# Turning the inner values of five feed-forward groups by VectorE square blocks and copies instead of TensorE transposes

## What was changed

In groups 0 to 4 PE no longer transposes `val_rows`. DVE transposes each 32 x 32 block in place of PE's 128 x 128 pieces (`val_turn`), which leaves the blocks in the wrong quarter of the partitions. Sixteen copies of 32 partitions x 128 elements then carry them to `valT` in SBUF: eight on GpSimd, one after another, and eight on ACT behind the `val_high` of the next group. DVE multiplies from `valT` in place of bank 7. The last group of two tiles keeps PE's transposes. In group 0 the product with `hidden` is put ahead of the down weights' splits; two semaphores elsewhere are merged into others.

```diff
+BLOCKS = P // HROWS
+POOL_BLOCKS = 2
+            val_turned = sb(w, "val_turned", [P, BANK])
+            valT = sb(w, "valT", [P, GRP, P])
+        def val_block(t, b):
+            turned = val_turned[:].rearrange("p (f b r) -> p f b r", b=BLOCKS, r=HROWS)
+            return (valT[HROWS * b:HROWS * (b + 1), :, HROWS * t:HROWS * (t + 1)],
+                    turned[HROWS * t:HROWS * (t + 1), :, b, :])
...
 @@ gpsimd
+            def val_moves(g):
+                if g > 0:
+                    pool.wait_ge(s["inner_done"], g)
+                else:
+                    pool.wait_ge(s["x1_squared"], KT // 2)
+                pool.wait_ge(s["val_turns"], g + 1)
+                for t in range(POOL_BLOCKS):
+                    for b in range(BLOCKS):
+                        at = (g * POOL_BLOCKS + t) * BLOCKS + b
+                        if at > 0:
+                            pool.wait_ge(s["valT_moved"], at)
+                        dst, src = val_block(t, b)
+                        nc.gpsimd.tensor_copy(dst, src).then_inc(s["valT_moved"], 1)
+            for g in range(NG - 1):
+                val_moves(g)
...
 @@ tensor
             for g in range(NG - 1):
-                if g > 0:
-                    val_transposes(g)
                 if g + 1 < NG - 1:
                     gate_pair(2 * g + 2)
-                if g == 0:
-                    val_transposes(0)
                 val(g + 1)
...
-                        val_transposes(NG - 1)
+                        last_val_transposes()
...
 @@ scalar
+            def val_moves(g):
+                act.wait_ge(s["val_turns"], g + 1)
+                if g > 0:
+                    act.wait_ge(s["inner_done"], g)
+                for t in range(POOL_BLOCKS, BLOCKS):
+                    for b in range(BLOCKS):
+                        dst, src = val_block(t, b)
+                        A(dst, src, ACT.Copy).then_inc(s["valT_carried"], 1)
...
             val_high(1)
+            val_moves(0)
             for g in range(NG - 2):
                 if g > 0:
                     inner_high(g)
-                for f in group_tiles(g):
+                    first = 0
+                else:
+                    down_high(0)
+                    inner_high(0)
+                    first = 1
+                for f in group_tiles(g)[first:]:
                     down_high(f)
-                if g == 0:
-                    inner_high(g)
                 gelu(2 * g + 2)
                 val_out(g + 1)
                 val_high(g + 2)
+                val_moves(g + 1)
                 gelu(2 * g + 3)
...
 @@ vector
+            def val_turn(g):
+                n = group_cols(g)
+                dve.wait_ge(s["val_scaled"], g + 1)
+                if g > 0:
+                    dve.wait_ge(s["valT_moved"], g * POOL_BLOCKS * BLOCKS)
+                    dve.wait_ge(s["valT_carried"], g * (BLOCKS - POOL_BLOCKS) * BLOCKS)
+                nc.vector.transpose(val_turned[:, 0:n], val_rows[:, 0:n]).then_inc(s["val_turns"], 1)
...
             def inner_out(g):
                 n = len(group_tiles(g))
-                dve.wait_ge(s["valT_ready"], g + 1)
+                if g < NG - 1:
+                    dve.wait_ge(s["valT_moved"], (g + 1) * POOL_BLOCKS * BLOCKS)
+                    dve.wait_ge(s["valT_carried"], (g + 1) * (BLOCKS - POOL_BLOCKS) * BLOCKS)
+                    src = valT
+                else:
+                    dve.wait_ge(s["valT_ready"], 1)
+                    src = bank[7].rearrange("p (f n) -> p f n", n=P)
...
+            val_turn(0)
             val_low(1)
             for g in range(NG - 2):
+                inner_out(g)
                 if g > 0:
-                    inner_out(g)
                     inner_low(g)
...
                 gate_taps(2 * g + 2)
+                val_turn(g + 1)
                 val_low(g + 2, (0, 1))
```

More of the change, by code:

```diff
@@ L47 @@
 HKEYS = S - P
-LATE_PLACED = 2 * (P // HROWS) ** 2
+BLOCKS = P // HROWS
+POOL_BLOCKS = 2
+LATE_PLACED = 2 * BLOCKS ** 2
 HALO_PLACED = 1 + PAIRS * (P // HROWS)
@@ L229, in build @@
         names = """x_high x_low w_high w_low k_step k_ready k_read k_high k_low q_high q_low
-            squared var_ready root_ready rstd_ready ones_rounded diag_ready row_ready row_read const_set own_scaled own_ready own_read sig_done u_done halo_set conv_ready
+            squared var_ready root_ready rstd_ready ones_rounded diag_ready row_ready row_read const_set own_scaled own_ready own_read sig_done halo_set conv_ready
             pool_mean job_ready z_ready z_read stick_done tr_ready tr_read at_zero halo_placed late_placed
@@ L234, in build @@
             col_ready col_set gate_ready gate_read taps_done gelu_done val_high val_low val_ready val_scaled
-            valT_ready inner_done inner_high inner_low down_high down_low down_done
+            val_turns valT_moved valT_carried valT_ready inner_done inner_high inner_low down_high down_low down_done
             y_ready fin_squared fin_part power_set y_gained fin_rstd act_step dve_step pool_step""".split()
@@ L244, in build @@
                             ("wk", KT), ("wv", W_SLOTS), ("xn", TT), ("own", OWN_SLOTS), ("wout", KT),
-                            ("gate", TT), ("val", 2), ("down", 4), ("xo", 1), ("fg", 1), ("y", 2)):
+                            ("gate", TT), ("val", 2), ("down", 4), ("xo", 1), ("fg", 1), ("y", 1)):
             dma[name] = [sem(f"{name}_loaded{n}") for n in range(slots)]
@@ L492, in _ @@
             sp.wait_ge(y_done[1], 1)
-            sp.dma_start(out[:, BANK:], fg[:, BANK:]).then_inc(dma["y"][1], 16)
-            for h in range(2):
-                sp.wait_ge(dma["y"][h], 16)
+            sp.dma_start(out[:, BANK:], fg[:, BANK:]).then_inc(dma["y"][0], 16)
+            sp.wait_ge(dma["y"][0], 32)
         @block.gpsimd
@@ L861, in val, with last_val_transposes @@
                 ins.then_inc(s["val_ready"], 1)
-            def val_transposes(g):
-                pe.wait_ge(s["val_scaled"], g + 1)
-                if g == 0:
[L866 to L869, removed]
+            def last_val_transposes():
+                pe.wait_ge(s["val_scaled"], NG)
+                pe.wait_ge(s["col_set"], 1)
+                for n in range(len(group_tiles(NG - 1))):
                     ins = nc.tensor.transpose(bank[7][:, n * P:(n + 1) * P], val_rows[:, n * P:(n + 1) * P], ident)
@@ L1123, in val_out @@
                     act.wait_ge(s["col_set"], 1)
+                else:
+                    act.wait_ge(s["val_turns"], g)
                 A(val_rows[:, 0:n], bank[6][:, 0:n], ACT.Copy, scale=rstd2_col[:]).then_inc(s["val_scaled"], 1)
+            def val_moves(g):
[6 more added lines that the diff above has]
+                        A(dst, src, ACT.Copy).then_inc(s["valT_carried"], 1)
             def inner_high(g):
@@ L1277, in _ @@
             for i in range(2):
-                tt(conv_u[:, i, :], conv_u[:, i, :], sig[:, i, :], ALU.mult).then_inc(s["u_done"], 1)
-            dve.wait_ge(s["u_done"], 2)
+                own.mark(tt(conv_u[:, i, :], conv_u[:, i, :], sig[:, i, :], ALU.mult))
+            own.wait()
             taps(6)
@@ L1398, in inner_low @@
                    ALU.subtract).then_inc(s["inner_low"], 1)
+            def val_turn(g):
[5 more added lines that the diff above has]
+                nc.vector.transpose(val_turned[:, 0:n], val_rows[:, 0:n]).then_inc(s["val_turns"], 1)
             def inner_out(g):
                 n = len(group_tiles(g))
-                dve.wait_ge(s["valT_ready"], g + 1)
+                if g < NG - 1:
+                    dve.wait_ge(s["valT_moved"], (g + 1) * POOL_BLOCKS * BLOCKS)
+                    dve.wait_ge(s["valT_carried"], (g + 1) * (BLOCKS - POOL_BLOCKS) * BLOCKS)
+                    src = valT
+                else:
+                    dve.wait_ge(s["valT_ready"], 1)
+                    src = bank[7].rearrange("p (f n) -> p f n", n=P)
                 dve.wait_ge(s["gelu_done"], (GRP * g + n) // 2)
-                tt(inner[:, 0:n, :], bank[7].rearrange("p (f n) -> p f n", n=P)[:, 0:n, :], hidden[:, g % 2, 0:n, :],
+                tt(inner[:, 0:n, :], src[:, 0:n, :], hidden[:, g % 2, 0:n, :],
                    ALU.mult).then_inc(s["inner_done"], 1)
@@ L1411, in _ @@
             nc.vector.tensor_copy(rstd2_col[:], bank[7][:, 0:1]).then_inc(s["col_set"], 1)
+            val_turn(0)
             val_low(1)
             for g in range(NG - 2):
+                inner_out(g)
                 if g > 0:
-                    inner_out(g)
                     inner_low(g)
-                for f in group_tiles(g):
+                    first = 0
+                else:
+                    down_low(0)
+                    inner_low(0)
+                    first = 1
+                for f in group_tiles(g)[first:]:
                     down_low(f)
-                if g == 0:
-                    inner_out(g)
-                    inner_low(g)
                 gate_taps(2 * g + 2)
+                val_turn(g + 1)
```

## What the kernel has to compute

```python
h2 = rmsnorm(x, norm2_g[l])
val, gate = jnp.split(h2 @ ffn_up[l], 2, axis=-1)
gate = jax.nn.gelu(causal_dwconv(gate, ffn_dw_w[l], ffn_dw_b[l]), approximate=False)
x = x + (val * gate) @ ffn_down[l]
return rmsnorm(x, final_g)
```

## Baseline

| what | before |
|---|---|
| median of 3 runs | 266.49 us (266.22 to 266.96) |
| profiled execution, own time | 267.43 us |
| its span, slowest core (core 2) | 265.6 us (cores 263.3 to 265.6) |
| granted TensorE clock, all cores | 0.993 to 0.998 of full speed |
| busy: PE / DVE / ACT / POOL | 97% / 74% / 52% / 14% of the span |
| POOL after 165 us | one operation of 0.6 us |
| chain that ended last | PE 94%, DMA 3%, ACT 1%; the transposes (L870) 1% |
| DMA busy, 186 to 240 us | 97% to 100% in each stretch of 9 us |
| DVE square-block transpose, 128 x 1024 f32, two in a row | 2.53 us, so 1.26 us each |
| DVE idle ahead of `val_lo` in a full group (204.12 us), for ACT | 2.01 us |

### One profiled run, no edit

How to read it: one execution, slowest core, us unless ns; L and a number is a source line. 1 busy time by engine, 2 the same in 40 slices (tenths; PEclk the granted TensorE clock), 3 DMA queues, 4 the chain that set the end, 5 groups by cost and what they waited for, 6 DMA issues and landing times.

```text
span 265.6 us, 4197 instructions; the slowest of 8 cores (263.3 to 265.6 us)
## 1 busy us (share of the span) xinstructions
PE 257.0 (97%) x1628; PEld 224.5 (85%) x1628; DVE 195.7 (74%) x353; ACT 136.9 (52%) x210; POOL 37.7 (14%) x71
## 2 busy tenths in 40 slices
PE   8799999999999999999999999999999999999991
PEld 8588888899977778877799999989988988999980
DVE  1566532696989999997983659596986896878852
ACT  3666385636015476656620852573565357545712
POOL 1102320267074000032500030000000000000000
PEclk9999999999999999999999999999999999999997
DMA  5999999959602522228998899919999999993002
GB/s 88 333 233 287 291 307 313 355 194 290 207 0 81 158 79 94 74 72 207 326 312 299 294 250 327 342 56 251 329 324 318 324 346 327 322 311 126 2 0 79
DMA packets 19044, 59.30 MB, mean 223 GB/s; under 512 B 2000, under 2 KB 4432, under 8 KB 18384
## 3 DMA queue, kind: packets, MB, share of 16 engines
q1 hardware_dynamic: 18736, 58.75, 70.3%
q10 hardware_dynamic: 288, 0.27, 0.3%
HBM read 58.49 MB, written 0.52 MB: 222 GB/s over the span
## 4 chain that ended last, share of the span: by engine, by line
PE 94%; DMA 3%; ACT 1%; POOLq 0%; issue 0%; SPq 0%; DVE 0%; ACTq 0%
PE psum L605 39%; PE psum L611 17%; PE psum L845 15%; PE psum L673 7%; PE psum L812 6%; PE psum L769 3%; DMA x_raw<-in_xT 3%; PE psum L704 2%; PE psum L728 2%; PE psum L870 1%; PE psum L715 1%; PE psum L749 0%; PE psum L910 0%; ACT x_hi L949 0%; ACT fg L1165 0%; ACT val_raw L1162 0%
## 5 line engine op out<-in xcount | busy, mean ns | idle before, releaser
L845 PE MATMUL psum<-x1g,gate_w 128*128 128x130 f32 x352 | 41.3, 275 | 0.0
L845 PEld LDWEIGHTS psum<-x1g,gate_w 128*128 128x128 f32 x352 | 40.6, 191 | 0.4
L1346 DVE TENSOR_TENSOR val_lo<-val_raw,val_hi 128x1024 fp32r<-128x1024 f32 (+1 forms) x24 | 26.0, 1133 | 15.9 <-ACT val_hi L1087 15.9
L611 PE MATMUL psum<-x_hi,w_hi 128*128 128x512 f32 x64 | 24.6, 391 | 1.8 <-ACT x_hi L949 1.8
L605 PE MATMUL psum<-w_hi,x_hi 128*128 128x512 f32 x64 | 26.0, 406 | 0.0
L605 PE MATMUL psum<-w_hi,x_lo 128*128 128x512 f32 x64 | 25.0, 391 | 0.0
L605 PE MATMUL psum<-w_lo,x_hi 128*128 128x512 f32 x64 | 25.0, 390 | 0.0
L611 PE MATMUL psum<-x_lo,w_hi 128*128 128x512 f32 x64 | 24.9, 389 | 0.0
L611 PE MATMUL psum<-x_hi,w_lo 128*128 128x512 f32 x64 | 24.9, 389 | 0.0
L1087 ACT ACTIVATE val_hi<-val_raw 128x1024 fp32r<-128x1024 f32 (+1 forms) x24 | 21.6, 976 | 0.0
L1299 DVE TENSOR_TENSOR_SCAN keep<-keep,xog 128x1024 f32<-128x1024 f32 (+1 forms) x9 | 20.3, 2257 | 0.9 <-ACT keep L1006 0.9
(11 more groups left out here) (179 smaller groups left out, 519.8 us busy)
## 6 DMA issues: line engine op xcount, KB each, us to landing
gate_w<-in_gate_w SPq DMA_DIRECT2D x22, 512.0 KB, 10.3
val_raw<-in_val_w SPq DMA_DIRECT2D x5, 2048.0 KB, 14.2
own_w<-in_own_w SPq DMA_DIRECT2D x10, 512.0 KB, 15.0
down_raw_a<-in_down_w SPq DMA_DIRECT2D x10, 512.0 KB, 7.3
down_raw_b<-in_down_w SPq DMA_DIRECT2D x10, 512.0 KB, 8.1
x_raw<-in_xT SPq DMA_DIRECT2D x16, 256.0 KB, 8.2
wk_raw<-in_wk SPq DMA_DIRECT2D x8, 256.0 KB, 8.5
xn_a<-in_xn SPq DMA_DIRECT2D x4, 512.0 KB, 7.7
```

What stands on the lines that cost most here:

```text
L611: return mm(bank[PAIRS * h + c].rearrange("p (t n) -> p t n", n=P), (w_hi, w_lo)[a][:, k, c * P:(c + 1) * P], (x_hi, x_lo)[b][:, HT * h:HT ...
L845: ins = mm(bank[4 + m % 2][:, i * 256:i * 256 + EXT], gate_w[:, (f + i) % TT, k, :], x1g[:, k, :], start=(k == 0 and i == 0), stop=(k == K ...
L1346: tt(val_lo[:, k, 0:n], val_raw[:, g % 2, k, 0:n], val_hi[:, k, 0:n].bitcast(F32), ALU.subtract).then_inc(s["val_low"], 1)
```

## Expected

TensorE was taken to bound the stretch (94% of the chain of waits). Of 2.2 us saved there, a stall of about 0.8 us leaves 1.4 us: 266.49 - 1.4 = 265.1 us, range 264.3 to 266.6 us.

## Measured

New time over old: 1.0089, so slower.

The change makes the kernel slower: 268.68 us, median of 6 runs (267.81 to 269.44), against 266.41 us before (265.82 to 266.96, 6 runs, three more than in the first table). The ratio is 1.0089 with a 95% interval of 1.0073 to 1.0104.

A forecast was written before the change was run, and what follows sets the result against it.

The forecast's parts named there:

- The saving on TensorE: Groups 0 to 4: dropping four transposes per group saves 0.44 us each, 5 x 0.44 = 2.2 us.
- The block transpose in DVE's idle time: In each of five groups: a block transpose of about 0.65 us on DVE fits in its 2.01 us idle.
- GpSimd's copies within 6.8 us: Before the product with hidden: eight copies at an estimated 0.4 us take 3.2 us of the 6.8 us available.
- ACT's eight copies, ending before the product: After the high parts: copies at 0.27 to 0.42 us end at 209.1 to 210.3 us, before the product at 210.69.
- DVE and ACT therefore keep their pace: Across the groups: the added transpose and copies do not slow DVE or ACT, and DMA requests keep pace too.
- the low part of the fifth group's product start about 0.8 us earlier: Group 4 on DVE: some 0.8 us gained from an earlier gate pair and no waiting for transposes; ready near 249.9 us.
- TensorE's wait: Ahead of group 4's down products: TensorE arrives at 249.1 us and stalls about 0.8 us for the low part.
- The rival of the forecast: GpSimd's copies, slowed beside DVE, take over 0.85 us each; at 1.2 us, about 269 us; slower had chance 0.13.

## Afterwards

### Why the prediction was wrong

The forecast was 265.1 us, 1.4 us faster than before; measured was 268.68 against 266.41 us, 2.3 us slower. The main cause: DVE's work, one operation behind the other, sets when the down products of the fifth group of channels can start, and GpSimd's copies make that work 1.5 us longer. TensorE then waits 2.7 us for DVE, and behind the wait its clock falls on some cores. With GpSimd's forty copies alone left out, and DVE's product reading the turned blocks where they lie, the kernel took 264.90 us against 265.88 before; the changed kernel's ratio of 1.0089 became 0.9967.

- **The saving on TensorE**, 5 x 0.44 = 2.2 us, was right. TensorE ends the last value product 85.44 us behind the second norm (248.40 - 162.96), where it ended it at 87.61 us before (251.44 - 163.83): 2.2 us earlier.
- **The block transpose in DVE's idle time** was right: 0.71 us against an estimated 0.65, and the idle time of 2.01 us holds it.
- **GpSimd's copies within 6.8 us** was right for four groups, with 4.1 to 4.7 us for eight copies, though not the estimated 3.2. In the first group they took 6.25 us, and the product with the gate waited 1.24 us for them. There the change had put the product ahead of the down weights' splits, and DVE reached it 5.0 us after the first copy had started (170.37 to 175.41 us). That group's own time table was not worked out; the term was taken from a later group.
- **ACT's eight copies, ending before the product**: they took 2.63 us, 0.33 each, within the forecast's bound of 0.42, and hold back the gelu without reaching the product in the later groups. In the first group they do reach it: without GpSimd's copies the product still waited 0.88 us for ACT's, and the high part behind them held DVE another 0.40 us. That group stayed 0.7 us longer than before.
- **"DVE and ACT therefore keep their pace" is the step that failed.** DVE's pace was looked at for the waits that the copies add, and only in a later group, and not for the durations of DVE's own operations beside the copies. A full group went from 17.58 to 17.90 us, and back to 17.6 without GpSimd's copies. The forecast had the low part of the fifth group's product start about 0.8 us earlier, because DVE no longer waits for TensorE there; that gain is real, 0.86 us. But the low part starts 1.2 us later (87.4 against 86.2 us behind the norm). The parts add up to 1.2 us: 1.24 us of wait for GpSimd in the first group, less 0.70 us of a wait for ACT that the new order hides, 0.31 us for longer low parts, 3 x 0.32 us in the next three groups, 0.26 us at the end, less the 0.86 us. Without GpSimd's copies that low part starts 1.5 us earlier, at 85.9. Less than 0.2 us of this is from the first group, where ACT's copies would hold DVE anyway; the rest is the longer operations.
- **TensorE's wait** was forecast at 0.8 us and is 2.7 us, as DVE is 2.0 us later than forecast.
- **What such a wait costs beside itself** was not in the forecast. Behind the wait the granted clock was 0.50 for some 3 us, the 1.2 GHz level, on three of the eight cores in the profiled execution; on the slowest, six products took 0.63 in place of 0.39 us and the first 0.80. In each of the six runs three to five cores show a mean clock of at most 0.992, and the slowest core is always one of them. With the wait filled by 22 unread transposes, and the down products starting no earlier, the kernel took 266.82 us, 0.36% above before and not 0.89%: 1.4 us of the loss are the clock's, and 0.9 us DVE's.
- **The rival of the forecast** had GpSimd slowed beside DVE, over 0.85 us a copy, and so late in every group. It named the right pair of engines. Copies beside low parts did take 1.18 us, but most took 0.30, and only in the first group did DVE wait for them: what cost in the others was what they did to DVE's own operations.

That TensorE's time had no worth here is shown by putting it back. With twenty unread transposes at the old places the kernel took 266.50 us, 0.24% above before and 0.6% below the changed kernel. And with the order at the end altered, so that the fifth group's product goes ahead of two low parts of weights that are needed later, it took 265.75 us against 265.88 (ratio 0.9989 to 1.0013): the loss is gone, but no gain shows, because TensorE still waits for DVE, 0.8 us ahead of the fifth group's down products and 0.6 us ahead of the last group's, 1.9 us together with the slower first products behind them. That DVE would end up just behind TensorE the forecast did read: before the change its low part ended only 0.6 us ahead of the products that need it, so of 2.2 us saved on TensorE all but 0.6 had to be earned on DVE too. It missed how much DVE would lose on the way there.

The change in durations follows which operations meet. The Trainium skill, page "SBUF — State Buffer", section "Who interferes with whom", says that a DVE instruction with two SBUF inputs contends with a GpSimd instruction that reads SBUF. The trace agrees: the low parts of the value weights (1.22 to 1.26 us on average) and the gate taps (348 to 363 ns), both with two SBUF tensors, became longer, while the gate rows from PSUM (0.42 us) and the tensor_scalar taps (0.60 us for two) did not change. Without GpSimd's copies they are back at 1.22 us and 346 ns.

### What to carry to other kernels

Before work is taken from the engine that bounds the kernel, find the last product of each stage and note how far ahead its input is ready: that slack, here 0.6 us, is all that can be gained unless the feeding engine gets there earlier too, and moving work onto it or beside it spends the slack. Work the time table out for the first group as well, where the order differs from the later ones. Copies on GpSimd are not free for a busy DVE even where nothing waits for them: compare the durations of DVE's two-input operations with and without them. A new wait on TensorE can cost more than its idle time, here 1.4 us at the lower clock, so ask of every such wait what the clock does behind it.

### What the runs showed of the hardware

- A GpSimd copy of 32 x 128 float32 took 0.30 us with DVE idle and 1.18 us beside DVE's low parts of 1.22 us; DVE lost 0.08 us per low part (4.94 against 4.63 us for four) and 0.05 us per gate tap. The page "SBUF — State Buffer" of the Trainium skill, in "SBUF: two separate sides", says of the ports shared by the two engines that the instruction that starts first has them for its whole length and the other fully blocks. GpSimd's 1.18 us look like that; DVE's 0.08 us are less than a whole copy of 0.30, and what makes them so short is not settled here.
- The same wait of 2.7 us on all cores was followed by the lower clock on three of eight; waits of 0.3 to 1.2 us in the kernels of the experiments were followed by it on none of the profiled cores up to the last product.
- ACT carried a 32 x 128 block to other partitions in 0.31 us (one every 0.33 us), GpSimd in 0.30 (one every 0.35 us), and DVE turned 128 x 512 in square blocks in 0.71 us.
